# ScalarE's order in the narrow expert blocks: high parts of down units ahead of the next block's turned rows

**Trace summary.** One profiled execution on the slowest core, in us unless ns is written; L12 is line 12 of the kernel. 1 busy time (PEld: TensorE's weight loads), 2 busy tenths in 40 slices (PEclk: granted clock), 3 DMA queues, 4 the chain that ended last, 5 costly groups with the idle time before them and its releaser, 6 DMA issues.

```text
span 3016.6 us, 33666 instructions
## 1 busy us (share of the span) xinstructions
PE 2796.2 (93%) x12976; PEld 2007.7 (67%) x12976; DVE 1603.4 (53%) x2021; ACT 1150.8 (38%) x1502; POOL 240.3 (8%) x232
## 2 busy tenths in 40 slices
PE   5987899999999999999699879999999978999998
PEld 3855675556655545666377568888877746888886
DVE  5557644566655545665464535444465475434445
ACT  3342313455544534554232234323353265322334
POOL 1064630000000000000100000000000000000000
PEclk8998989999999999999789789999999989999999
DMA  7234739999999989999832123232322201233210
GB/s 232 71 127 135 278 128 396 410 414 416 416 415 412 418 353 359 418 418 419 338 118 85 56 91 92 90 105 91 105 93 74 85 9 42 88 95 105 87 53 28
DMA packets 163338, 615.95 MB, mean 204 GB/s; under 512 B 15349, under 2 KB 33795, under 8 KB 112644
## 3 DMA queue, kind: packets, MB, share of 16 engines
q1 hardware_dynamic: 149232, 571.39, 50.3%
q0 software_dynamic: 9840, 30.78, 3.0%
q10 hardware_dynamic: 4100, 11.59, 1.0%
HBM read 596.88 MB, written 25.43 MB: 206 GB/s over the span
## 4 chain that ended last, share of the span: by engine, by line
PE 42%; DVE 6%; DMA 1%; ACT 1%; issue 1%; DVEq 0%; SPq 0%; POOL 0%; ACTq 0%; POOLq 0%
PE ps L274 41%; DVE arena L194 2%; DVE arena_r L205 1%; ACT arena L239 1%; DMA ring<-row_scratch 1%; DVE H L194 1%; PE ps L290 0%; DVE arena L217 0%; DMA ring<-s_ww 0%; DVE arena L213 0%; DVE H L205 0%; DVE arena L205 0%; ACT wunits L468 0%; DVE ring_r L478 0%; DVE arena L201 0%
## 5 line engine op out<-in xcount | busy, mean ns | idle before, releaser
L274 PE MATMUL ps<-arena_r,wunits 128*128 128x512 f32 (+1 forms) x3552 | 1112.0, 395 | 15.6 <-DVE arena_r L194 7.9
L478 DVE TENSOR_TENSOR ring_r<-ring,wunits 128x1024 fp32r<-128x1024 f32 (+1 forms) x513 | 615.7, 1223 | 648.0 <-ACT wunits L468 634.4
L468 ACT ACTIVATE wunits<-ring 128x1024 fp32r<-128x1024 f32 (+1 forms) x513 | 529.1, 1049 | 733.9 <-PE ps L274 698.7
L274 PEld LDWEIGHTS ps<-arena_r,wunits 128*128 128x128 f32 x3552 | 671.7, 190 | 165.3 <-issue 15.8
L274 PE MATMUL ps<-arena_r,ring_r 128*128 128x512 f32 (+1 forms) x1776 | 695.6, 392 | 0.0
L274 PE MATMUL ps<-wunits,arena_r 128*128 128x512 f32 x1792 | 511.8, 398 | 3.7 <-ACT wunits L468 3.7
L274 PEld LDWEIGHTS ps<-wunits,arena_r 128*128 128x128 f32 x1792 | 334.0, 188 | 89.7 <-ACT wunits L468 11.1
L274 PEld LDWEIGHTS ps<-arena_r,ring_r 128*128 128x128 f32 x1776 | 337.7, 190 | 70.8
L274 PE MATMUL ps<-ring,arena 128*64 128x512 f32 (+1 forms) x1328 | 337.5, 602 | 11.1 <-issue 6.4
L274 PE MATMUL ps<-arena 128*64 128x512 f32 (+10 forms) x1580 | 278.9, 424 | 49.7 <-DVE arena L194 17.0
L274 PEld LDWEIGHTS ps<-arena 128*64 128x64 f32 (+4 forms) x1580 | 151.2, 183 | 158.8 <-issue 96.2
(11 more groups left out here) (178 smaller groups left out, 1821.6 us busy)
## 6 DMA issues: line engine op xcount, KB each, us to landing
ring<-in_w_gu SPq DMA_DIRECT2D x163, 1024.0 KB, 16.3
ring<-in_w_down SPq DMA_DIRECT2D x125, 1024.0 KB, 15.7
arena<-in_w_gu SPq DMA_DIRECT2D x93, 1024.0 KB, 15.6
ring<-in_w_ada SPq DMA_DIRECT2D x48, 512.0 KB, 5.6
ring<-in_ffn_w_gate SPq DMA_DIRECT2D x44, 512.0 KB, 3.7
ring<-in_ffn_w_up SPq DMA_DIRECT2D x44, 512.0 KB, 3.7
ring<-in_ffn_w_down SPq DMA_DIRECT2D x40, 512.0 KB, 3.6
ring<-in_diff_w_qkv SPq DMA_DIRECT2D x24, 512.0 KB, 3.6
```

The source lines that it names most:

```text
L274: ins = self.e.matmul(o, l_, r_, start=start, stop=stop, skip_group_check=True)
L468: q.inc(q.e.activation(h, raw, ACT.Copy), (st.tag, "hi", i))
L478: q.inc(q.e.tensor_tensor(lo, raw, h.bitcast(F32), ALU.subtract), (st.tag, "lo", i))
```

**Starting point.**

| what | value |
|---|---|
| time, median of 3 | 3017.06 us (3013.04 to 11242.05) |
| profiled execution, its own time | 3018.45 us |
| its span in the profile | 3016.6 us |
| TensorE matmul busy | 2796.2 us, 93% |
| VectorE busy | 1603.4 us, 53% |
| ScalarE busy | 1150.8 us, 38% |
| high parts of units (L468) | 513, 1049 ns each |
| low parts of units into the ring (L478) | 513, 1223 ns each |
| weights, w_gu into the ring | 163 transfers of 1024 KB, 16.3 us from issue to landing |
| weights, w_down into the ring | 125 transfers of 1024 KB, 15.7 us |

**Task.**

```python
def expert_block(args):
    xblk, e = args
    gu = xblk @ w_gu[e] + b_gu[e]
    gate, up = jnp.split(gu, 2, axis=-1)
    gate = jnp.minimum(gate, SWIGLU_LIMIT)
    up = jnp.clip(up, -SWIGLU_LIMIT, SWIGLU_LIMIT)
    act = (up + 1.0) * gate * jax.nn.sigmoid(SWIGLU_ALPHA * gate)
    return act @ w_down[e] + b_down[e]
```

**Change tried.** In every narrow block from 3 on, ScalarE's list takes the four high parts (down units 0 to 3 of wide block e-1) before the high half of the turned rows of wide block e+1. VectorE's and TensorE's lists stay as they are.

```diff
                 halves_act(q, MOE, ("at", e - 1), ATh)
                 if e == TWIN + 1:
                     twin_copy_act(q, "twin at", TWT)
+                four_units(q, conv_hi)
                 if e + 1 < N_BLK:
                     xturn_act(q, MOE, e + 1)
-                four_units(q, conv_hi)
                 narrow_gate_act(q, e)
                 four_units(q, conv_hi)
                 four_units(q, conv_hi)
```

**Forecast.** Transfers were taken to set the pace of the expert stage. About 0 saved with weights early, plus a 2.9 us lag paid once or twice with weights late (3 to 6 us in all), gave 3020 us, range 3010 to 3034.

**Effect.** Run time stayed within half a per cent, up by 0.21%.

With the change the kernel takes 3024.35 us (median of 22 runs) against 3017.87 us (22 runs before): ratio 1.0021, 95% interval 1.0011 to 1.003, so slower by 3.3 to 9.1 us. Two runs of each kernel took 4.0 to 11.2 ms and are left out of the ratio and its interval. The profiled execution took 3026.26 us, its span is 3024.4 us.

The account below looks back on a forecast made before the run.

Parts of the forecast that it names:

- 5.6 us more: Wide blocks with late weights: first low part near 993.0 instead of 987.36, so TensorE stands about 5.6 us longer.
- Weights early: no gain: Expert stage, blocks whose weights lie there in time: VectorE's unchanged order holds the low parts, saving about 0.
- The loss is not paid in every pair: Expert stage, late weights: transfers run on, so after a lag paid once or twice the period is DMA's again.
- the strongest way to a clearly slower end: TensorE frees buffers too late, the queue runs dry: 14 wide blocks pay 5.6 us, 78 us, 3095 us; over 2% slower 0.03.
- the lag: TensorE falling behind where weights are late: 5.6 - 2.7 = 2.9 us, paid once or twice, 3 to 6 us in all.
- the 2.7 us: Late weights: wide starts 63.97 us apart against 61.28 without DMA wait, so 2.7 us per pair already lost to transfers.

**Why the prediction was right, and which term was mis-sized.**

**The forecast.** 3 to 6 us slower, 3020 us; measured were 3024.35 against 3017.87 us, 6.5 us in the medians, 3.3 to 9.1 us by the interval. Within 2%, as forecast, and in the range of 3010 to 3034 us.

**The main cause.** ScalarE and VectorE take fixed lists in order. Of each unit of a wide block's weights ScalarE makes the high part and VectorE then the low part; the next wide block's rows, which TensorE turns (transposes), are split in the same way. The change put four units ahead of the turned rows in ScalarE's list alone. With weights late, ScalarE stood 4.86 us for the down weights and was still at their high parts when TensorE had turned the rows; it took the rows 2.47 us later (985.72 to 988.19). VectorE, whose list still had the low half of these rows ahead of the units' low parts, came to the first unit's low part only when ScalarE had done four high parts and the rows. From the arrival of the weights to the first matmul with a low part it went from 2.44 us to 8.06 us, 5.6 us more, as forecast. With VectorE's list put in the same order the distance was 2.57 us, and most of the loss was gone: to the turned activations of wide block 18 the stage took 555.99 us, against 560.16 us with the late blocks in the new order and 554.44 us with them in the old (means of three profiles). The 1.6 us that are left fit the fifth unit, whose low part TensorE now passes 1.3 us later against the weights than in the old order (10.85 and 9.52 us). To ScalarE's first instruction behind all blocks it took 1013.73 us, against 1019.56 and 1013.70 us in the same two means; pairs of blocks with early weights, which became shorter too (59.3 us, not 61.2), have their part in that. The ratio of the whole time to the kernel before was 1.0003 (0.9988 to 1.0019), an interval wide enough that the times inside the stage are the firmer evidence.

**Weights early: no gain.** It was forecast that earlier high parts save nothing there, because VectorE is held by the turned rows. Pairs of blocks with early weights stayed 61.2 to 61.6 us apart in both kernels. With the new order in those blocks alone the expert stage took 955.02 us, against 957.84 and 954.74 us in two profiles of the kernel before; with the new order only in the narrow blocks from 7 to 21, 961.69 us, against 961.34 and 961.57 us with the whole change. All of the stage's loss comes from these eight blocks; in seven of them, 7 to 19, weights come late by the new order. Which blocks these are was read too narrowly: the two on which the forecast rested as early (turned rows at 668.67, high parts at 730.87) met no wait in the old order, but the new order asks for the weights earlier, and in them ScalarE now stood 3.79 and 5.01 us.

**The loss is not paid in every pair: right.** The transfers ran on. Counted from the start of the stage, ScalarE began on the down weights of wide block 18 at 564.8 to 566.3 us in all eight profiles, whatever the order; the strongest way to a clearly slower end, 5.6 us in each of 14 wide blocks or 78 us, would have moved it. The Trainium skill says in "Perfetto Trace Analysis", section Roofline, that the transfers of a single active core are bounded by its 16 DMA engines at about 435 GB/s; the 413 to 418 GB/s at a DMA share of 1.01 here lie 4 to 5% below it, which agrees with a stage close to that bound.

**The mis-sized term: the lag.** The forecast took the 2.7 us that a pair of blocks already lost to transfers off the 5.6 us, and called the rest, 2.9 us, TensorE's lag, paid once or twice. The 2.9 us came true for the start of the down product: TensorE's first matmul with a high part came 4.18 us behind the weights, where it had been 1.11 us, 3.1 us more. But the loss to transfers does not go away with that. It now stands behind that matmul, as a wait of 2.62 us for the low part, so TensorE passes the first low part 5.6 us later against the weights (8.06 us, not 2.44), and the weights come when they come. The lag is the whole 5.6 us. To the turned activations of wide block 18 the stage took 560.0, 559.9 and 560.6 us with the late blocks in the new order and 555.4, 553.9 and 554.1 us with them in the old: 5.7 us in the means. It is paid once: to the last wide block, 30, the means are 961.5 and 955.9 us, 5.7 us again, and against one profile of the kernel before it grew over three pairs of blocks (1.4, 4.2, 6.6 us) and then stayed at 6.1 to 6.6 us. That 2.9 taken twice, the upper end of the forecast, came out near 5.7 taken once is luck.

**A thing that was not forecast: the clock.** Behind TensorE's longer waits the granted clock fell for some microseconds from its upper level of 2.4 GHz towards the lower of 1.2 (0.72 in the mean from 990 to 995 us; four matmuls took 1.91 us, not 1.09). It did not make the loss where it was tried: with 12 matmuls put into the wait the clock stayed at 1.00, and the stage up to the same block took 560.46 us, against 559.94 and 559.97 us. There the arrival of weights sets the lag, whatever TensorE's clock on the way. Behind that block up to 1.5 us of the loss could be the clock's.

**Held by order.** The Trainium skill says in "PSUM — Partial Sum Buffer", section Engine vs sequencer instructions, that the queues of ScalarE and VectorE are strictly first in, first out. The trace agrees: rows that TensorE had turned by 985.72 us were taken by ScalarE at 988.19 us, right behind the last of the four units.

**What stays open.** The two first profiles differ by 7.8 us in their spans: 1.65 us less ahead of the stage, 3.5 us in it, 5.95 us behind it, where neither list is changed. From ScalarE's first instruction behind the last block on, where the lists do not differ, the eight profiles took 1509.7 to 1522.5 us; the cause of that spread was not looked into. It is wider than the effect, so a single whole time of this kernel does not show it; the medians of 22 runs and the times inside the stage do. How the loss would look with weights early in every block was not tried.

**What to carry to other kernels.**

When work moves up in one engine's list, look at what now stands behind it in that list, and whether a second engine's list has the old order: there the moved work's waits are passed on. In a stage paced by transfers, as here, a longer way from the arrival of data to its use was not added up over the blocks, nor lessened by the slack of each block; it was paid once, in full (5.6 us of way, 5.7 us of loss). Judge which data come late by the new order, which asks for them earlier. Put both lists in the same order before judging the move: here that left the whole time where it had been.

**What the runs showed of the hardware that was not expected.**

TensorE's wait of 2.62 us in a stage in which it is otherwise busy was followed by a granted clock of 0.72 in the 5 us stretch from 990 to 995 us (a wait of 4.11 us by 0.66 from 800 to 805 us), while with the wait cut to 1.07 us by added matmuls the clock stayed at 1.00. The length of the wait alone does not tell: with both lists changed TensorE stood six times for 2.33 to 2.35 us at the same unit, and behind three of these the clock fell to 0.66 to 0.69 of a 5 us stretch (at 870, 935 and 1060 us), behind the other three (ending at 741.95, 806.62 and 997.99 us) it did not fall. The stage of the kernel before spread from 954.7 to 957.8 us between two profiles, 1.6 us of it in the one interval (83.56 against 81.94 us) in which the first showed a lower clock (0.87 from 1070 to 1080 us) and the second did not.
